# Group B of a hybrid attention layer: sigmoids and a running product on three engines, in place of capped logarithms and a running sum on two

### What does this kernel compute?

```python
def stick_breaking(q, k, v, q_pos, k_pos):
    z = jnp.einsum('bqhd,bkhd->bhqk', q, k, preferred_element_type=jnp.float32) * (q.shape[-1] ** -0.5)
    vis = k_pos[None, :] < q_pos[:, None]
    log_beta = jnp.where(vis, jax.nn.log_sigmoid(z), NEG_INF)
    log_keep = jnp.where(vis, jax.nn.log_sigmoid(-z), 0.0)
    later = lax.cumsum(log_keep, axis=3, reverse=True) - log_keep
    w = jnp.exp(log_beta + later)
    return jnp.einsum('bhqk,bkhd->bqhd', w.astype(v.dtype), v)
```

### What does the change do?

ScalarE now reads the scores twice: sigmoid(-z), what is kept, and sigmoid(z), the stick. VectorE scans the kept parts backwards with a product, and copies one column on where an item continues another. GpSimd multiplies the stick with the running product, shifted by one column. The excess, the cap, exp, ln, the subtraction and the last exp are gone, and with them the fifth buffer of weights. TensorE transposes an item one step earlier (at step s the item s - 1, before s - 2) and makes the output one step earlier. GpSimd's splits of low parts, which stood in a row before, now stand between its products, by the step at which ScalarE makes the high part.

```diff
-        for s in range(-2, self.per + 4):
+        for s in range(-2, self.per + 3):
...
-            if s - 4 in self.ends:
-                self.pe_out(e, j, self.ends[s - 4], more)
-            if 0 <= s - 2 < self.per:
-                self.pe_turn_item(e, j, s - 2)
+            if s - 3 in self.ends:
+                self.pe_out(e, j, self.ends[s - 3], more)
+            if 0 <= s - 1 < self.per:
+                self.pe_turn_item(e, j, s - 1)
...
         if i >= 4:
-            e.wait_ge(self.mid, j * self.per + i - 2)
+            e.wait_ge(self.stick, j * self.per + i - 2)
...
-            self.sc_logs(e, j, s + 1)
-            self.sc_above(e, j, s + 2)
-            self.sc_exp(e, j, s - 1)
+            self.read_item(e, "s", j, s - 2, more)
+            self.sc_sigmoids(e, j, s + 2)
...
+    def sc_sigmoids(self, e, j, i):
+
+        if i >= self.per:
+            return
+        m, (nq, w) = self.m, self.size(i)
+        z = m.ps4[i % 4][0:nq, 0:w]
+        e.wait_ge(self.scores, j * self.per + i + 1)
+        if i >= 4:
+            e.wait_ge(self.probs, j * self.per + i - 3)
+        e.activation(self.product(i)[0:nq, 512 - w:512], z, ACT.Sigmoid, scale=-1.0).then_inc(self.keep, 1)
+        if i >= 4:
+            e.wait_ge(self.turned, j * len(self.uses) + 4 + i - 3)
+        e.activation(self.work(i)[0:nq, 0:w], z, ACT.Sigmoid).then_inc(self.stick, 1)
...
-            self.ve_sum(e, j, s)
-            self.ve_cap(e, j, s + 2)
+            self.read_item(e, "v", j, s - 2, more)
+            self.ve_product(e, j, s + 2)
...
-            self.read_item(e, "v", j, s - 3, more)
...
-        e.tensor_tensor_scan(wk[:, ::-1], wk[:, ::-1], over[:, ::-1], initial, ALU.add, ALU.add).then_inc(self.mid1, 1)
+        e.tensor_tensor_scan(kept[:, ::-1], kept[:, ::-1], kept[:, ::-1], initial, ALU.mult, ALU.min).then_inc(self.mid1, 1)
         e.wait_ge(self.mid1, j * self.per + i + 1)
         if i in self.carries:
-            e.tensor_copy(carry, wk[:, 0:1]).then_inc(self.carried, 1)
-            e.wait_ge(self.carried, j * len(self.carries) + self.carries.index(i) + 1)
-        e.tensor_tensor(wk, m.ps4[i % 4][0:nq, 0:w], wk, ALU.subtract).then_inc(self.mid, 1)
+            e.wait_ge(self.probs, j * self.per + i - 1)
+            e.tensor_copy(self.product(i + 2)[0:nq, 512:513], kept[:, 0:1]).then_inc(self.carried, 1)
+
+    def po_weights(self, e, j, i):
+
+        if i >= self.per:
+            return
+        nq, w = self.size(i)
+        wk = self.work(i)[0:nq, 0:w]
+        e.wait_ge(self.stick, j * self.per + i + 1)
+        e.wait_ge(self.mid1, j * self.per + i + 1)
+        if not self.last(i):
+            e.wait_ge(self.carried, j * len(self.carries) + self.carries.index(i - 2) + 1)
+        e.tensor_tensor(wk, wk, self.product(i)[0:nq, 512 - w + 1:513], ALU.mult).then_inc(self.probs, 1)
+
+    def gpsimd(self, e, j, more):
...
+        for s in range(-2, self.per):
+            if more and s == 5:
+                e.wait_ge(self.kv_out, j * 64 + 64)
+                e.wait_ge(self.turned, j * len(self.uses) + 4)
+                m.apart(e)
+                load_caches(e, m, io, j + self.p0 + 1)
+            self.po_weights(e, j, s + 2)
+            if more and s in self.SPLITS:
+                st.split_low(e, j + self.p0, self.SPLITS[s])
```

More of the change, by code:

```diff
@@ L433, in __init__ @@
         if kind == "B":
-            self.rest = sem("above_cut")
+            self.keep, self.stick = sem("keep"), sem("stick")
         self.turned, self.back_s, self.back_v = sem("turned"), sem("turned_read_by_scalar"), sem("turned_read_by_vector")
         self.scores = sem("scores")
-        self.v1, self.front, self.mid1, self.mid = sem("vector_part"), sem("front"), sem("mid_part"), sem("mid")
-        self.s1, self.logs, self.probs = sem("scalar_part"), sem("logs"), sem("probs")
+        self.v1, self.front, self.mid1 = sem("vector_part"), sem("front"), sem("mid_part")
+        self.probs = sem("probs")
         self.out, self.kept = sem("out"), sem("output_kept")
@@ L497, in wk @@
         m = self.m
-        if self.kind == "B":
-            return m.run[:, 0:1024] if u % 3 == 2 else m.wk[:, u % 3, :]
         if self.kind == "D":
@@ L538, in pairs @@
         if body == self.scalar:
-            e.preload_act_table_set("natural_log_exp_and_others")
+            e.preload_act_table_set("sigmoid_and_others" if self.kind == "B" else "natural_log_exp_and_others")
         if last:
@@ L635, in pe_scores @@
             e.wait_ge(self.front, j * UNITS + 2 * t - 2)
-        if self.kind in "BC" and t:
-            e.wait_ge(self.mid if self.kind == "B" else self.probs, j * UNITS + 2 * t + heads[0] - 1)
+        if self.kind == "C" and t:
+            e.wait_ge(self.probs, j * UNITS + 2 * t + heads[0] - 1)
         if nq < P:
             m.apart(e)
-        marked = self.kind == "B" or (self.kind == "C" and nq == P)
+        marked = self.kind == "C" and nq == P
         for c in range(0, w, 512):
@@ L652, in pe_scores @@
         for h in heads:
[L653 to L657, removed]
+            if marked:
                 e.matmul(m.ps[h][0:CHUNK, w - CHUNK:w], m.ones[:, 0:CHUNK], m.causal[:, P - CHUNK:P], start=True, stop=True,
@@ L707, in scalar @@
                 st.move_scalar(e, j + self.p0 + 1)
-            if kind == "B":
-                self.sc_rest(e, j, step + 1)
-                self.sc_sticks(e, j, step)
+            if kind != "A":
                 self.sc_weights(e, j, step + 1)
[L712 to L720, removed]
+            if step >= 2 and step % 2 == 0:
+                self.sc_output(e, j, step // 2 - 1)
+            self.read_unit(e, "s", j, step, more)
             if step == -1:
@@ L741, in wait_v_free @@
             e.wait_ge(self.kv_out, j * 64 + 64)
[L743 to L759, removed]
     def sc_output(self, e, j, t):
@@ L778, in sc_weights @@
         e.wait_ge(self.front, j * UNITS + u + 1)
[L779 to L783, removed]
+        if kind == "C":
             if u >= 2:
@@ L877, in vector @@
                 self.read_v(e, "v", j)
-            if kind != "B":
-                self.read_unit(e, "v", j, step, more)
+            self.read_unit(e, "v", j, step, more)
     def ve_front(self, e, j, u):
@@ L889, in ve_front @@
         e.wait_ge(self.scores, j * UNITS + u + 1)
-        back = {"A": 3, "B": 3, "C": 2, "D": 4}[kind]
+        back = {"A": 3, "C": 2, "D": 4}[kind]
         if u >= back:
@@ L902, in ve_front @@
                 e.tensor_scalar(neg, mx, m.sink[0:nq, u % 2:u % 2 + 1], -1.0, ALU.max, ALU.mult).then_inc(self.front, 1)
-        elif kind == "C":
+        else:
             e.tensor_reduce(mx, ps[0:nq, 0:w], AX.X, ALU.max).then_inc(self.mid1, 1)
@@ L906, in ve_front @@
             e.tensor_scalar(neg, mx, -C_SCALE, None, ALU.mult).then_inc(self.front, 1)
[L907 to L928, removed]
     def ve_scale(self, e, j, u):
@@ L1013, in __init__ @@
         self.carries = [i for i, x in enumerate(self.items) if x[2]]
+        assert all(i % 4 >= 2 for i in range(self.per) if not self.last(i))
     def last(self, i):
@@ L1020, in work, with product @@
     def work(self, i):
[L1022 to L1028, removed]
+        m, s = self.m, i % 4
+        return m.wk[:, s // 2, 512 * (s % 2):512 * (s % 2) + 512]
+    def product(self, i):
+        m, s = self.m, i % 4
+        return m.products[:, s, :] if s < 2 else m.run[:, 516 * (s - 2):516 * (s - 2) + 516]
     def results_at(self, step):
@@ L1124, in scalar @@
             st.wait_moved(e, j + self.p0)
-        for s in range(-2, self.per + 6):
+        for s in range(-2, self.per + 5):
             if more:
@@ L1132, in scalar @@
                 st.move_scalar(e, j + self.p0 + 1)
-            self.sc_logs(e, j, s + 1)
-            self.sc_above(e, j, s + 2)
-            self.sc_exp(e, j, s - 1)
+            self.read_item(e, "s", j, s - 2, more)
+            self.sc_sigmoids(e, j, s + 2)
             if s == -2:
                 self.read_v(e, "s", j)
-            self.read_item(e, "s", j, s - 3, more)
-            if s - 5 in self.ends:
-                self.sc_output(e, j, self.ends[s - 5])
+            if s - 4 in self.ends:
+                self.sc_output(e, j, self.ends[s - 4])
     def size(self, i):
@@ L1175, in vector @@
             st.wait_moved(e, j + self.p0)
-        for s in range(-2, self.per + 6):
+        for i in (2, 3):
+            e.memset(self.product(i)[:, 512:513], 1.0)
+        for s in range(-2, self.per + 5):
             if more:
@@ L1201, in ve_sum, with ve_product @@
-    def ve_sum(self, e, j, i):
-        if not 0 <= i < self.per:
+    def ve_product(self, e, j, i):
+        if i >= self.per:
             return
-        m, (nq, w) = self.m, self.size(i)
+        nq, w = self.size(i)
         t, h, a, b = self.items[i]
-        wk, over = self.work(i)[0:nq, 0:w], self.above(i)[0:nq, 0:w]
-        carry = m.mx[0:nq, h:h + 1]
-        initial = 0.0
```

(43 more changed lines are left out.)

### Where does the old version spend its time?

How to read it: one execution, slowest core, us unless ns; L and a number is a source line. 1 busy time by engine, 2 the same in 40 slices (tenths; PEclk the granted TensorE clock), 3 DMA queues, 4 the chain that set the end, 5 groups by cost and what they waited for, 6 DMA issues and landing times. The chain is left out here.

```text
span 3194.5 us, 49403 instructions
## 1 busy us (share of the span) xinstructions
PE 2974.8 (93%) x17560; PEld 2605.3 (82%) x17560; DVE 1812.4 (57%) x3313; ACT 971.6 (30%) x2197; POOL 675.1 (21%) x376
## 2 busy tenths in 40 slices
PE   6999999999899999999989999988989999999996
PEld 5877877756899999999988755554579999999996
DVE  4444477772765656565555255655366565656565
ACT  3443477760411111111131133455241111111112
POOL 2111111100432333232331100000043332333230
PEclk8998999999999999999999999999999999999998
DMA  2111111000111111111011100000011111111111
GB/s 94 41 50 57 49 35 37 27 18 27 66 42 48 40 47 46 42 45 43 27 52 34 46 9 8 7 11 26 23 60 41 47 40 47 40 47 42 45 33 56
DMA packets 52783, 127.38 MB, mean 40 GB/s; under 512 B 11760, under 2 KB 19968, under 8 KB 52640
## 3 DMA queue, kind: packets, MB, share of 16 engines
q1 hardware_dynamic: 44160, 108.33, 10.6%
q0 software_dynamic: 5312, 16.80, 1.5%
q10 hardware_dynamic: 3168, 0.18, 0.1%
HBM read 111.52 MB, written 13.76 MB: 39 GB/s over the span
## 5 line engine op out<-in xcount | busy, mean ns | idle before, releaser
L1474 PE MATMUL ps<-hh,wh 128*128 128x384 f32 (+1 forms) x2096 | 691.0, 330 | 13.7 <-DVE hl L182 7.6
L1474 PE MATMUL ps<-hl,wh 128*128 128x384 f32 (+1 forms) x2096 | 690.3, 329 | 0.0
L1474 PE MATMUL ps<-hh,wl 128*128 128x384 f32 (+1 forms) x2096 | 689.5, 329 | 0.0
L1608 POOL TENSOR_TENSOR wl<-raw,wh 128x1024 fp32r<-128x1024 f32 x132 | 382.4, 2897 | 1013.8 <-ACT wh L1542 1013.8
L1474 PEld LDWEIGHTS ps<-hh,wh 128*128 128x128 f32 x2096 | 396.3, 189 | 17.3 <-DVE hl L182 9.1
L1474 PEld LDWEIGHTS ps<-hh,wl 128*128 128x128 f32 x2096 | 396.7, 189 | 0.0
L1474 PEld LDWEIGHTS ps<-hl,wh 128*128 128x128 f32 x2096 | 395.0, 188 | 0.4
L1542 ACT ACTIVATE wh<-raw 128x1024 fp32r<-128x1024 f32 x132 | 138.6, 1050 | 428.0 <-PE pot L1508 295.8
L1552 ACT ACTIVATE tail<-u 128x2 f32<-128x2 f32 x88 | 17.9, 203 | 713.2 <-DVE u L1662 713.2
L1680 DVE SCALAR_TENSOR_TENSOR gates<-u,par,gates 128x1090 f32<-128x1090 f32 x88 | 203.8, 2316 | 3.1
L303 PE MATMUL pot<-hh_mix,wh_mix 128*128 128x384 f32 (+1 forms) x504 | 183.5, 364 | 12.2 <-DVE k_next L341 5.9
(11 more groups left out here) (327 smaller groups left out, 6173.4 us busy)
## 6 DMA issues: line engine op xcount, KB each, us to landing
raw<-in_ffn_w SPq DMA_DIRECT2D x132, 512.0 KB, 3.2
w<-in_w SPq DMA_DIRECT2D x64, 256.0 KB, 2.6
raw_mix<-in_w SPq DMA_DIRECT2D x12, 512.0 KB, 3.5
w<-in_w_out SPq DMA_DIRECT2D x16, 256.0 KB, 2.6
strip<-in_bias POOLq DMA_DIRECT2D x5, 640.0 KB, 4.3
x<-in_x SPq DMA_DIRECT2D x4, 768.0 KB, 9.3
out_y<-x SPq DMA_DIRECT2D x2, 1536.0 KB, 6.4
out_bv<-vt POOLq DMA_DIRECT2D x4, 512.0 KB, 3.0
```

The source lines that it names most:

```text
L1474: mm = e.matmul(bank[:, 0:b - a], w[:, n % 3, k * P:(k + 1) * P], x[:, k, a:b], start=k == 0 and first, stop=k == KT - 1 and w is m.wl)
L1608: e.tensor_tensor(m.wl[:, n % 3, :], m.raw[:, n % 3, :], m.wh[:, n % 3, :].bitcast(F32), ALU.subtract).then_inc(self.low, 1)
```

### How long did it take before?

| | before |
|---|---|
| measured time, median of 3 | 3195.14 us |
| span of the profiled execution | 3194.5 us |
| PE busy | 2974.8 us (93%) |
| DVE busy | 1812.4 us (57%) |
| ACT busy | 971.6 us (30%) |
| POOL busy | 675.1 us (21%) |

### What was expected?

TensorE was taken to bound group B, so only its idle time could be won. Four pairs win 16 us, three lose 6, some 10 net, taken as 8: 3187 us, 3173 to 3202 eight times in ten.

### Did it help?

The edit cost 1.8% of the run time.

The changed kernel takes 3252.78 us (median of 4 runs, 3250.25 to 3257.51), the kernel before 3196.05 us beside it: ratio 1.018, 95% interval 1.0165 to 1.0194. It is 57 us slower, where 8 us less was forecast.

The account below looks back on a forecast made before the run.

Parts of the forecast that it names:

- TensorE is the limit, and the change can win only its idle time: Group B: TensorE's matmuls are busy 75.75 of 83.00 us a pair, so at most 7.25 us a pair can be won.
- Shorter queues on VectorE win 3 us a pair on its copies of results: Group B: without cap and subtraction, TensorE's 4.2 us of waits a pair for VectorE's copies shrink by about 3 us.
- The other waits: Group B: TensorE's waits besides those for VectorE's copies of results shrink by 1 us a pair.
- the first term: Group B: the win of about 3 us a pair on TensorE's waits for VectorE's copies of the next pair's results.
- Late low parts cost 1 us each, twice in each of three pairs: Group B: GpSimd makes its product before the low part, stalling TensorE 2 us a pair, 6 us in all.
- The forecast way to a slower kernel: Group B: late low parts hold TensorE 4 to 5 us each; 27 us lost against 16 won, 3206 us.
- The sum: Group B: four pairs win 16 us, three lose 6; some 10 us net, taken as 8.

### Why was the prediction wrong?

**The main cause of the 57 us: the change placed ScalarE's copy of transposed weights ahead of its sigmoids.** For the first item of each query tile that copy waits for TensorE's output matmuls of the tile before, since they still read its target. ScalarE was idle there for 174.6 us in group B (42.7 before); in step 8 of the second pair its next scores had been ready for 2.7 us when the copy began. All that follows from a sigmoid (scan, product, VectorE's next copy of a result, GpSimd's next low part of the weights) came later with it. Moving that one call behind the sigmoids, with nothing else touched, brought the kernel from 3252.8 to 3185.2 us, which is faster than before the change (ratio 0.9963, interval 0.9951 to 0.9974). The Trainium skill states the rule behind it ("PSUM — Partial Sum Buffer", section "Engine vs sequencer instructions"): ScalarE's queue is strictly first in, first out. The trace agrees: at one such copy ScalarE stood idle for 3.21 us, and the sigmoid behind it started 3.2 us after its scores were done.

**"TensorE is the limit, and the change can win only its idle time": right.** The matmuls are the same 17560. With ScalarE's copy moved back behind the sigmoids they were busy for 311.8 us in the four pairs, against 312.7 before, and TensorE's idle time went from 30.9 to 17.9 us: that is where the win came from. VectorE had 25 us a pair less to do in that kernel, where I had said 28, and ScalarE 27, and all of that brought no more.

**"Shorter queues on VectorE win 3 us a pair on its copies of results": the step that failed.** I counted the work in VectorE's queue and not what the work waits for. TensorE's waits for VectorE's copies of results grew from 14.1 to 36.0 us over four pairs, because the scan ahead of the copy waited for a sigmoid that stood behind ScalarE's copy. The change moved that copy in plain sight in the diff; the prediction says nothing of the move, nor of what that copy waits for besides its transpose, the output matmuls. With the copy behind the sigmoids the mechanism worked as argued: the waits fell to 6.6 us (3.7 + 1.9 + 1.0), 7.5 us less than before the change, where I had said 12 (3 us in each of four pairs). The other waits, for scores and for read-back weights, fell from 10.4 to 2.5 us with the copy there, some 2 us a pair where I had said 1. That this kernel's 3185.2 us lie so near the forecast of 3187 is in part luck: the first term fell short of the forecast, and the other waits and the low parts came out better than it.

**"Late low parts cost 1 us each, twice in each of three pairs": the place was right, the count and the size wrong.** They cost 4.9 us, once a pair, 14.7 us. The late sigmoid is most of that: with ScalarE's copy moved back and nothing else, 0.8 us once a pair are left, 2.5 us in all, less than the 6 forecast. With the low part made ahead of the product on GpSimd and nothing else, the kernel took 3228.1 us, 24.7 us back; with both, 3175.6 us, 20 us faster than before.

**The forecast way to a slower kernel** was GpSimd's late low parts holding TensorE for 4 to 5 us, as its products and the scans slow each other. The 4.9 us came, once a pair, but this reason was a small part. In one step TensorE waited 4.91 us for a low part in the changed kernel and 0.84 with ScalarE's copy moved back. Of these 4.1 us, the low part's own time beside a scan (2.18 us against 1.27) is 0.9, and the sigmoid that starts 3.2 us late is the rest.

**The sum had no term for the clock, and that is half of the loss.** I priced a stall at its own length. Group B became 56.5 us longer: 29.0 us of more idle time on TensorE, and 27.5 us by which the same matmuls were busy longer. Around that 4.91 us wait the windows of the changed kernel read (us, then busy time of PE, PEld, DVE, ACT and POOL, then granted clock):

```profile
512.00:517.60 5.60, 3.20 (x27) 2.46 (x25) 2.07 (x3) 3.23 (x7) 0.77 (x1) 1.00 0.00 0
...
520.10:524.00 3.90, 3.89 (x12) 2.80 (x13) 0.00 (x0) 0.00 (x0) 2.24 (x2) 0.50 0.25 76
524.00:528.00 4.00, 4.00 (x27) 3.32 (x26) 0.00 (x0) 0.14 (x1) 0.00 (x0) 0.70 0.15 57
528.00:532.00 4.00, 2.12 (x8) 2.12 (x8) 2.30 (x6) 1.41 (x6) 1.28 (x2) 0.73 0.00 0
532.00:536.00 4.00, 4.00 (x19) 2.98 (x18) 0.58 (x1) 1.81 (x4) 0.00 (x0) 0.84 0.00 0
536.00:540.00 4.00, 4.00 (x27) 3.21 (x26) 2.78 (x3) 1.45 (x3) 1.78 (x2) 1.00 0.00 0
```

And single matmuls of 384 columns in the same stretch:

```profile
514.68 0.34 PE L303 MATMUL pot<-hl_mix,wh_mix 128*128 128x384 f32 x1
...
520.59 0.52 PE L303 MATMUL pot<-hl_mix,wh_mix 128*128 128x384 f32 x1
...
529.88 0.69 PE L303 MATMUL pot<-hh_mix,wh_mix 128*128 128x384 f32 x1 [1.88 <-DVE k_next L341]
530.37 0.52 PE L303 MATMUL pot<-hl_mix,wh_mix 128*128 128x384 f32 x1
...
534.97 0.34 PE L303 MATMUL pot<-hl_mix,wh_mix 128*128 128x384 f32 x1
```

TensorE stood still until 520.11 and came back at half clock, the 1.2 GHz level, where a matmul of 384 columns took 0.52 us instead of 0.34. Between 524 and 528 us it was granted both levels (0.70 in the mean); then it waited 1.88 us for VectorE's copy of a result and came back at half clock a second time. From about 535 us on such a matmul took 0.34 us again. So in this stretch two of TensorE's waits were each followed by half clock. With ScalarE's copy moved back, TensorE's busy time in the four pairs was 311.8 us against 340.2, at a granted clock of 0.98 to 1.00 against 0.88 to 0.95. The Trainium skill ("TensorE: Matmul & The Clock Gate", section "Loop structure matters more than you think") says that a long wait for a DMA between matmuls lets TensorE go to half clock. The rows above show the same fall after waits for GpSimd and VectorE, 4.91 and 1.88 us long.

### What carries over to other kernels?

When a diff reorders the calls of one engine's step, write down for each call everything it waits for, the release of its target included, and ask what stands behind it in that queue: a copy that waits for the bottleneck's own late work must not stand ahead of the work that feeds the bottleneck. Queues that get shorter win nothing if their first entry starts later. And price a stall of TensorE of some microseconds above its own length if the rows around it show the clock falling: here 29.0 us of more idle time on TensorE came with 27.5 us of slower matmuls.

### What did the runs show of the hardware that was not expected?

GpSimd's product of two 128x512 tiles took 1.09 us in step 8 of the second pair, and 1112 ns in the mean of 48 (mostly of 512 columns) in group B, where I had estimated 1.4 us from its low part of the same shape. It and VectorE cost each other time: scans of (mostly) 512 columns took 1325 ns in the mean with the products on GpSimd, 1168 ns with them on VectorE, and GpSimd's low parts 1687 ns in the mean against 1407 before the change. The Trainium skill ("GPSIMD Engine Reference", section "Key points") says that the two share their interfaces to SBUF and contend when VectorE reads two inputs there, as the scan does; these numbers agree. With ScalarE's copy moved back, scans and low parts took 1223 and 1385 ns in the mean with the products still on GpSimd, so the price hangs on what falls together in time. Still, the kernel with the low part first and the product on GpSimd (3228.1 us) beat the one with the product on VectorE (3244.5 us): VectorE's product took 758 ns in the mean (mostly of 512 columns) and stood ahead of the copies that TensorE waits for, and those waits grew from 37.6 to 46.5 us over the four pairs.
